# Later places for the samples' S and y in the tensor engine's order, y by channel in DRAM, the gating mask behind the scan's matrices, and a bf16 copy on GpSimd

### What is the reference?

```python
def ssm_branch(u, h0_re, h0_im, ...):                 # u: (nb, t, 512), 32 groups x 16 channels
    bu_re = jnp.einsum('gnc,btgc->btgn', bb_re, uf)   # S: inputs to 64 complex states per group
    ...
    p_re, p_im, h_re, h_im = lax.associative_scan(complex_affine_combine, (a_r, a_i, bu_re, bu_im), axis=1)
    ...
    y = (jnp.einsum('gcn,btgn->btgc', c_re, h_re) - jnp.einsum('gcn,btgn->btgc', c_im, h_im)
         + d_skip * uf).reshape(nb, t, SSM_WIDTH)
    z = jax.nn.gelu(y)
    out = z * jax.nn.sigmoid(z @ w_glu + b_glu)       # the GLU
    return out, h_re[:, -1], h_im[:, -1]

def gmlp_branch(u, v, ln_g, ln_b, w_s, b_s):
    vn = layer_norm(v, ln_g, ln_b)
    w = jnp.where(jnp.tril(...), w_s[:, :cl, :cl], 0) # the gating mask
    s = jnp.einsum('hts,bcshd->bcthd', w, vh) + ...   # chunks of 128 positions
    return u * s.reshape(nb, t, GMLP_WIDTH), vn

def token_mix(x, ...):
    proj = x @ w_in                                   # u, gmlp u and v, pool, gate logits
    y_a, y_b, y_c = ssm_branch(...), gmlp_branch(...), pool_branch(...)
    gates = sigmoid(proj[..., o4:] + b_gate)
    merged = gates_0 * (y_a @ w_br_ssm) + gates_1 * (y_b @ w_br_gmlp) + gates_2 * (y_c @ w_br_pool)
    return merged @ w_o, ...

def trunk_layer(x, ...):                              # called twice; prompts and samples each
    x1 = layer_norm(ALPHA * x + token_mix(x, ...))
    return layer_norm(ALPHA * x1 + conv_ffn(x1, ...))
```

### What does the change do?

PE does the samples' S after unit 0 rather than ahead of it, and the samples' y in two halves, ahead of the y of units 1 and 2; the DVE step that takes the samples' S goes behind unit 0's slots. PE does y of units 6 and 7 ahead of the second u projections 0 and 1. y of units 0 to 5 is written to DRAM by channel, in 16 transfers per unit instead of 2, and read back in 1 instead of 8. On DVE the gating mask comes behind `ssm_prep_dve`. The weights for the second u projection are asked for ahead of GpSimd's slot 18 instead of behind it. The bf16 copy of z goes from ScalarE (ACT) to GpSimd.

```diff
@@ -139,7 +139,8 @@
     o_v_s = dram("o_v_s", [L, 128, 256], "ExternalOutput")
     res = [dram(f"res{i}", [128, KC, NT], "Internal") for i in range(3)]
     us = nc.dram_tensor("us", [8, 512, 272], BF16, kind="Internal").ap()
-    ys = dram("ys", [8, 8, 128, 128], "Internal")
+    ys = dram("ys", [2, 8, 128, 128], "Internal")
+    yc_d = dram("yc_d", [6, 128, 8, 128], "Internal")
     yss = dram("yss", [32, 128, 16], "Internal")
 
     A = Arena(nc, st)
@@ -316,6 +317,7 @@
     ssm_scan = new("ssm_scan")
     ssm_evac = new("ssm_evac")
     ssm_mm = new("ssm_mm")
+    ssm_zb = new("ssm_zb")
     us_out = [new(f"us_out{i}") for i in range(4)]
     uss_out = new("uss_out")
     u_in = [new(f"u_in{i}") for i in range(2)]
@@ -652,6 +654,7 @@
 
     def ssm_ss_pe(l):
         us_in.wait_ge(pe, (l, "us"))
+        ssm_evac.wait_ge(pe, (l, "y", 0, 1))
         for gp in range(16):
             for ri in range(2):
                 for g2 in range(2):
@@ -665,11 +668,9 @@
         km_in.wait_ge(pe, (l, "km"))
         ssm_prep.wait_ge(pe, (l, "done"))
         ssm_scan.wait_ge(pe, (l, "H", n))
-        if n == 0:
-            ssm_scan.wait_ge(pe, (l, "hso"))
-        elif n == 2:
-            ssm_evac.wait_ge(pe, (l, "ys", 1))
-        else:
+        if n in (1, 2):
+            ssm_evac.wait_ge(pe, (l, "ys", n - 1, 1))
+        elif n > 0:
             ssm_evac.wait_ge(pe, (l, "y", n - 1, 1))
         for gq in range(4):
             gp = cc * 4 + gq
@@ -682,18 +683,21 @@
                                    start=False, stop=ri == 1)
         i_.then_inc(ssm_mm.h, ssm_mm.tick((l, "y", n)))
 
-    def ssm_ys_pe(l):
+    def ssm_ys_pe(l, h):
+
         ssm_scan.wait_ge(pe, (l, "Hsm"))
-        ssm_evac.wait_ge(pe, (l, "y", 1, 1))
-        for gp in range(16):
+        ssm_evac.wait_ge(pe, (l, "y", h, 1))
+        if h == 0:
+            ssm_scan.wait_ge(pe, (l, "hso"))
+        for gp in range(8 * h, 8 * h + 8):
             for g2 in range(2):
                 out = yspsum(g2)[:, gp, :]
-                h = slice(64 * g2, 64 * g2 + 64)
+                part = slice(64 * g2, 64 * g2 + 64)
                 pe.matmul(out, Km[:, gp, g2], U[:, 2 * gp + g2, 256:272], start=True, stop=False)
                 for ri in range(2):
-                    i_ = pe.matmul(out, CA[h, ri, gp, 1:9].rearrange("p d c -> p (d c)"), Hs[h, ri, gp, 128:144],
+                    i_ = pe.matmul(out, CA[part, ri, gp, 1:9].rearrange("p d c -> p (d c)"), Hs[part, ri, gp, 128:144],
                                    start=False, stop=ri == 1)
-        i_.then_inc(ssm_mm.h, ssm_mm.tick((l, "ys")))
+        i_.then_inc(ssm_mm.h, ssm_mm.tick((l, "ys", h)))
 
     def ssm_y_act(l, n):
         ssm_mm.wait_ge(act, (l, "y", n))
@@ -705,20 +709,27 @@
                 ys_out[g2].wait_ge(act, (l, n - 1))
             act.copy(yev[g2], ypsum(g2)).then_inc(ssm_evac.h, ssm_evac.tick((l, "y", n, g2)))
 
-    def ssm_ys_act(l):
-        ssm_mm.wait_ge(act, (l, "ys"))
+    def ssm_ys_act(l, h):
+        ssm_mm.wait_ge(act, (l, "ys", h))
         uss_out.wait_ge(act, (l, "us"))
         for g2 in range(2):
-            act.copy(yevs[:, g2], yspsum(g2)).then_inc(ssm_evac.h, ssm_evac.tick((l, "ys", g2)))
+            act.copy(yevs[:, g2, 8 * h:8 * h + 8], yspsum(g2)[:, 8 * h:8 * h + 8]).then_inc(
+                ssm_evac.h, ssm_evac.tick((l, "ys", h, g2)))
 
     def ssm_y_sp(l, n):
         for g2 in range(2):
             ssm_evac.wait_ge(sp, (l, "y", n, g2))
-            sp.dma_start(out=ys[n].rearrange("(q h) p j -> h p q j", h=2)[g2], in_=yev[g2]).then_inc(
+            if n < 6:
+                by_ch = yc_d[n].rearrange("(q h c) t j -> h t c q j", h=2, c=16)
+                for t in range(8):
+                    sp.dma_start(out=by_ch[g2, t], in_=yev[g2][16 * t:16 * t + 16]).then_inc(
+                        ys_out[g2].h, ys_out[g2].tick((l, n) if t == 7 else None, 16))
+                continue
+            sp.dma_start(out=ys[n - 6].rearrange("(q h) p j -> h p q j", h=2)[g2], in_=yev[g2]).then_inc(
                 ys_out[g2].h, ys_out[g2].tick((l, n), 16))
 
     def ssm_ys_sp(l):
-        ssm_evac.wait_ge(sp, (l, "ys", 1))
+        ssm_evac.wait_ge(sp, (l, "ys", 1, 1))
         for g2 in range(2):
             sp.dma_start(out=yss.rearrange("(q h) p j -> h p q j", h=2)[g2], in_=yevs[:, g2]).then_inc(
                 yss_out.h, yss_out.tick((l, "ys") if g2 else None, 16))
@@ -827,9 +838,13 @@
             ys_out[g2].wait_ge(sp, (l, n))
         if n >= 4:
             y_in[n % 4].wait_ge(sp, (l, n - 4))
+        if n < 6:
+            sp.dma_start(out=z[:, cc, :, hv * 128:hv * 128 + 128], in_=yc_d[n]).then_inc(
+                y_in[n % 4].h, y_in[n % 4].tick((l, n), 16))
+            return
         for gi in range(8):
             sp.dma_start(out=z[16 * gi:16 * gi + 16, cc, :, hv * 128:hv * 128 + 128],
-                         in_=ys[n, gi].rearrange("(t c) j -> c t j", c=16)).then_inc(
+                         in_=ys[n - 6, gi].rearrange("(t c) j -> c t j", c=16)).then_inc(
                 y_in[n % 4].h, y_in[n % 4].tick((l, n) if gi == 7 else None, 16))
 
     def ssm_ys_back(l):
@@ -864,7 +879,12 @@
         ssm_scan.wait_ge(act, (l, "z", n))
         o = z_of(z, n)
         act.activation(o, o, AF.Gelu_apprx_tanh).then_inc(ssm_evac.h, ssm_evac.tick((l, "z", n)))
-        ssm_evac.on(act, act.copy(z_of(zb, n), o), (l, "z", n)).then_inc(ssm_evac.h, ssm_evac.tick((l, "zb", n)))
+
+    def ssm_zb_pool(l, n):
+        ssm_evac.wait_ge(pool, (l, "z", n))
+        if n == 0:
+            ssm_mm.wait_ge(pool, (l, "y", 7))
+        pool.tensor_copy(z_of(zb, n), z_of(z, n)).then_inc(ssm_zb.h, ssm_zb.tick((l, "zb", n)))
 
     def glu_steps(hv):
 
@@ -876,7 +896,7 @@
 
     def ssm_glu_pe(l, hv):
         wglu_in.wait_ge(pe, (l, "wglu"))
-        ssm_evac.wait_ge(pe, (l, "zb", (3, 7, 8)[hv]))
+        ssm_zb.wait_ge(pe, (l, "zb", (3, 7, 8)[hv]))
         for q, (oc, s0, ns, j0, nj) in enumerate(glu_steps(hv)):
             r = GLU0[hv] + q
             if r >= 4:
@@ -1322,25 +1342,25 @@
             slot_proj_pe(l, t)
         ssm_k_pe(l)
         ssm_s_pe(l, 0)
-        ssm_ss_pe(l)
         for n in range(8):
             for i, t in enumerate(UNITS[n]):
                 slot_proj_pe(l, t)
                 if i == 1:
+                    if n in (1, 2):
+                        ssm_ys_pe(l, n - 1)
                     ssm_y_pe(l, n)
-                    if n == 1:
-                        ssm_ys_pe(l)
                 slot_map_pe(l, t)
                 if i == 0:
                     ssm_s_pe(l, n + 1)
+            if n == 0:
+                ssm_ss_pe(l)
             if n == 6:
                 ssm_s_pe(l, 7)
-                ssm_ur_pe(l, 0)
                 ssm_y_pe(l, 6)
             if n == 7:
-                ssm_ur_pe(l, 1)
+                ssm_ur_pe(l, 0)
                 ssm_y_pe(l, 7)
-        for n in range(2, 5):
+        for n in range(1, 5):
             ssm_ur_pe(l, n)
         ssm_glu_pe(l, 0)
         for n in range(5, 9):
@@ -1365,9 +1385,9 @@
             for i, t in enumerate(UNITS[n]):
                 slot_proj_act(l, t)
                 if i == 1:
+                    if n in (1, 2):
+                        ssm_ys_act(l, n - 1)
                     ssm_y_act(l, n)
-                    if n == 1:
-                        ssm_ys_act(l)
                 slot_map_act(l, t)
             if n >= 6:
                 ssm_y_act(l, n)
@@ -1384,17 +1404,18 @@
             merge_step_act(l, s)
 
     def mix_dve(l):
+        ssm_prep_dve(l)
         gmlp_mask_dve(l)
-        ssm_prep_dve(l)
         for t in range(UNITS[0][0]):
             slot_dve(l, t)
         for n in range(8):
             ssm_chain_dve(l, n)
             if n == 0:
                 ssm_first_h_dve(l)
-                ssm_last_h_dve(l)
             for t in UNITS[n]:
                 slot_dve(l, t)
+            if n == 0:
+                ssm_last_h_dve(l)
         for n in range(5):
             ssm_skip_dve(l, n)
         ssm_gate_dve(l, 0)
@@ -1419,13 +1440,16 @@
         ssm_mm.wait_ge(pool, (l, "us"))
         win_pool(l, "g", O1, O3, win_g)
         for t in range(LAST):
-            slot_pool(l, t)
             if t == NB + OFF:
                 gm_mm.wait_ge(pool, (l, "v", NB - 1))
                 win_pool(l, "r", 0, O1, win_r)
+            slot_pool(l, t)
         po_dve.wait_ge(pool, (l, "d", 3, 4))
         pool.dma_start(out=wglu, in_=w_glu[l]).then_inc(wglu_in.h, wglu_in.tick((l, "wglu"), 16))
-        merge_pool(l, range(KC))
+        merge_pool(l, (0,))
+        for n in range(9):
+            ssm_zb_pool(l, n)
+        merge_pool(l, range(1, KC))
         ssm_scan.wait_ge(pool, (l, "ya", 19))
 
     def wo_pool(l):
@@ -1442,10 +1466,10 @@
         pool_out_sp(l, 0)
         pool_past_sp(l, 1)
         ssm_y_sp(l, 1)
+        pool_out_sp(l, 1)
+        ssm_y_sp(l, 2)
         ssm_ys_sp(l)
         ssm_ys_back(l)
-        pool_out_sp(l, 1)
-        ssm_y_sp(l, 2)
```

### Where does the old version spend its time?

How to read it: one execution, slowest core, us unless ns; L and a number is a source line. 1 busy time by engine, 2 the same in 40 slices (tenths; PEclk the granted TensorE clock), 3 DMA queues, 4 the chain that set the end, 5 groups by cost and what they waited for, 6 DMA issues and landing times.

```text
span 2855.3 us, 35547 instructions; the slowest of 8 cores (2842.6 to 2855.3 us)
## 1 busy us (share of the span) xinstructions
PE 2125.7 (74%) x12255; PEld 1079.7 (38%) x12456; DVE 1721.1 (60%) x2555; ACT 1108.6 (39%) x1516; POOL 378.1 (13%) x470
## 2 busy tenths in 40 slices
PE   4474799986488687886745748999764986878876
PEld 2342344442233254443424423444322332534433
DVE  7678354436667546774558783544366675557736
ACT  2221432324465426552332214323244663256523
POOL 1256000001100010000102650000011000100001
PEclk9776899998699898998877768999986998999988
DMA  9656612332384214320173556113323842143202
GB/s 151 71 32 28 119 28 48 56 85 84 110 162 82 63 37 102 54 45 30 48 158 37 34 30 125 32 32 62 81 94 110 156 79 59 43 99 59 38 30 85
DMA packets 229680, 205.23 MB, mean 72 GB/s; under 512 B 121728, under 2 KB 183936, under 8 KB 226176
## 3 DMA queue, kind: packets, MB, share of 16 engines
q0 software_dynamic: 30512, 93.86, 20.7%
q1 hardware_dynamic: 198992, 109.09, 18.3%
HBM read 243.14 MB, written 52.42 MB: 104 GB/s over the span
## 4 chain that ended last, share of the span: by engine, by line
PE 46%; DVE 20%; issue 11%; ACT 10%; DMA 8%; SPq 3%; POOL 2%; DVEq 0%; ACTq 0%; POOLq 0%
PE psa L1718 13%; PE psa L1219 12%; PE psa L1747 10%; PE psa L1228 4%; DVE arena L1843 4%; ACT arena L1603 3%; DVE arena L741 3%; ACT arena L1777 3%; DVE arena L1853 2%; DMA arena<-xT 2%; ACT arena L1787 2%; DVE arena L346 2%; DVE arena L755 2%; DVE arena L1547 2%; SPq L831 2%
## 5 line engine op out<-in xcount | busy, mean ns | idle before, releaser
L1718 PE MATMUL psa<-arena 128*128 128x512 bf16 (+1 forms) x3448 | 666.0, 350 | 143.6 <-ACT arena L1777 137.1
L1843 DVE SCALAR_TENSOR_TENSOR arena<-arena 128x1184 f32<-128x1184 f32 (+1 forms) x352 | 465.7, 1365 | 210.1 <-ACT arena L1787 210.1
L1718 PEld LDWEIGHTS psa<-arena 128*128 128x128 bf16 x3520 | 316.2, 99 | 492.0 <-issue 175.8
L1747 PE MATMUL psa<-arena 128*128 128x512 bf16 (+2 forms) x2092 | 347.0, 327 | 80.1 <-DVE arena L1853 79.0
L1219 PE MATMUL psa<-arena 128*128 128x512 bf16 (+1 forms) x1886 | 386.3, 346 | 7.6 <-DVE arena L859 3.7
L1787 ACT ACTIVATE arena<-arena 128x1184 f32<-128x1184 f32 (+1 forms) x176 | 229.6, 1307 | 298.4 <-DVE arena L1832 163.0
L1528 DVE SCALAR_TENSOR_TENSOR arena<-arena,psa 128x512 f32<-128x512 f32 (+2 forms) x176 | 96.4, 557 | 371.8 <-PE psa L1747 210.7
L1591 ACT ACTIVATE arena<-arena 128x512 bf16<-128x512 f32 (+2 forms) x176 | 92.1, 531 | 518.8 <-DVE arena L1528 512.4
L1240 ACT ACTIVATE arena<-psa,arena 128x512 f32<-128x512 f32 (+1 forms) x240 | 149.5, 623 | 344.9 <-PE psa L1219 326.8
L1747 PEld LDWEIGHTS psa<-arena 128*128 128x128 bf16 x2112 | 186.6, 102 | 236.3 <-issue 91.0
L1219 PEld LDWEIGHTS psa<-arena 128*128 128x128 bf16 x1920 | 173.3, 98 | 187.3 <-issue 6.9
(11 more groups left out here) (146 smaller groups left out, 2333.4 us busy)
## 6 DMA issues: line engine op xcount, KB each, us to landing
arena<-w_up POOLq DMA_DIRECT2D x88, 512.0 KB, 5.1
res<-arena SPq DMA_DIRECT2D x44, 512.0 KB, 3.0
arena<-res SPq DMA_DIRECT2D x40, 512.0 KB, 6.3
arena<-w_m POOLq DMA_DIRECT2D x16, 1088.0 KB, 10.6
arena<-w_in POOLq DMA_DIRECT2D x8, 1024.0 KB, 16.9
ys<-arena SPq DMA_DIRECT2D x32, 256.0 KB, 6.0
arena<-ys SPq DMA_DIRECT2D x128, 64.0 KB, 2.5
arena<-xT SPq DMA_DIRECT2D x16, 512.0 KB, 8.0
```

Source lines behind the costliest of these rows:

```text
L1718: i_ = pe.matmul(out, wup[ui % 3][:, k, j, :], xb[:, k, c0:c0 + n], start=k == 0, stop=k == KC - 1)
L1747: i_ = pe.matmul(out, wdn[:, k, dc * 128:(dc + 1) * 128], rhs[:, k], start=k == 0, stop=k == NPAIR - 1)
L1843: step(dve.scalar_tensor_tensor(o, h[:, j, t:W + t], s_[:, c_:c_ + 1], o, ALU.mult, ALU.add), 1 if t == 2 else None)
```

### How long did it take before?

| | before |
|---|---|
| time of the profiled execution | 2856.33 us |
| its span, slowest core (all: 2842.6 to 2855.3 us) | 2855.3 us |
| PE busy | 2125.7 us (74%) |
| DVE busy | 1721.1 us (60%) |
| ACT busy | 1108.6 us (39%) |
| POOL (GpSimd) busy | 378.1 us (13%) |
| chain that ended last: PE, DVE, issue, ACT, DMA | 46%, 20%, 11%, 10%, 8% |

### Did it help?

The changed kernel took 2863.44 us, the median of 4 runs (2827.71 to 2942.88 us), beside 2869.31 us for the kernel before (4 runs). That is 32 us less (2869.31 x 0.0112), between 25 and 40 us by the interval.

What follows compares the result with a forecast made beforehand. No engine was taken as full in the mix: PE, DVE and transfers wait in fixed order; PE bounds the merge. 5 + 10 + 2 x 10 = 35 us gave 2836.55, with a little added 2839 us, range 2820 to 2862 us.

Steps and rivals of the forecast that it cites:

- Layer 0's front: Samples' S behind unit 0 frees PE and DVE; y of unit 0 still waits for its matrix: 5 of 11.3 us.
- Layer 1's front: With the mask last on DVE, the scan's matrices start about 10 us earlier, and all that follows too: 10 us.
- End of the scan: Both layers: z's first four units take 4 issues instead of 32, so z comes sooner: about 10 us less each.
- the first skip then waits for its projection: End of the scan: with z there early, the first skip waits for its projection, ending at 302.5 us or earlier.
- may cost one longer copy: Between skip and GLU: the GpSimd copy takes half the work from ScalarE, perhaps costing one longer copy; no size given.
- The way to the other side: 14 more stores per unit, 10.5 us of SyncE, delay ScalarE's eviction or z's loads: 42 us, about 2879 us; slower 0.07.

### Why was the prediction right, and where its reasons were not?

The forecast was 2839 us, 32.5 us less; measured were 32 us less by the ratio. That the two agree so closely is luck in part. The forecast's sum had 35 us: 5 in layer 0's front, 10 in layer 1's front and 10 at the end of the scan in each layer. The traces show 0.6, 8.8, 7.2 and 7.0 us there, and 3.9 us between S of unit 0 and y of unit 5 in layer 1, which the forecast put at nothing.

The main cause of the outcome is that SyncE, which issues all these transfers in order, has 4 of them to issue instead of 32 between the end of the gating branch and unit 6's store: the end of the scan, from y of unit 5 to the merge, became 7.2 and 7.0 us shorter in the two layers, and with y put back into its old form alone 8.0 and 6.0 us came back. The copy on GpSimd has a part in the same stretch: with it alone put back, 3.3 and 3.6 us came back. Put alone into the kernel before, y by channel shortened the stretch by only 2.8 and 1.4 us, though the time fell to a ratio of 0.9905 (0.9867 to 0.9942); its size by itself stays open. Next is the mask's place, 8.8 us in layer 1 (7.9 us came back with the mask alone put first), then the samples' work, some 4 us in layer 1.

- *Layer 0's front, 5 us for the samples' S moved behind unit 0.* The forecast was that the wait for the samples' u goes and that y of unit 0 then waits for its matrix. So it was: PE stood 20.9 us for that matrix. The size was wrong, since the next wait took nearly all of it: from S of unit 0 to y of unit 0 it is 39.2 instead of 41.0 us, and to y of unit 5 179.9 instead of 180.5 us. With the samples' S and y put back alone, S of unit 0 to y of unit 5 took 1.8 us more in layer 0, on the four cores whose clock there was as in the other runs, and 5.8 us more in layer 1. What gained in layer 1 is the samples' y in halves, as far as the stretches tell; S and y were not put back one by one. In one piece it stretched the gap from y of unit 1 to y of unit 2 to 34.2 us; in halves that gap is 27.1 us in both layers, and the one before it grew by 7.1 us in layer 0, which took all of it back, but by 2.7 us only in layer 1.
- *Layer 1's front, 10 us for the mask.* Right in mechanism and nearly in size: DVE's first step on the scan's matrices went from 12.0 to 1.5 us behind the start of the stage, and 8.8 us of these 10.5 reached S of unit 0.
- *End of the scan, 10 us in each layer.* The forecast had 4 issues instead of 32, z's first unit there early, and the first skip then waiting for its projection. The issues were right, 4.15 instead of 24.01 us on core 0; the size was too large (7.2 and 7.0), and the step "the first skip then waits for its projection" was wrong. The first skip waited for z's load (8.85 us on core 0) and moved by only 1.7 and 1.3 us against y of unit 5, and the projection's earlier weights and the new order of y and projection, put back together, changed nothing between z's first load and the merge (42.7 and 42.1 us instead of 42.1 and 42.3). What ended last was a chain through a queue: SyncE issues unit 6's store behind z's loads, ScalarE can't evict unit 7 before that store has left its buffer (it waited 22.06 us), and all gelus stand behind that eviction in ScalarE's order. The forecast also let z's loads begin when they had begun before. They began 9.0 and 8.6 us later against y of unit 5: the store of the gating branch's output o_v_s, which they wait for, was issued 2.8 and 2.9 us later and took some 6 us longer to land. So of the 17 us that the issues saved in each layer, unit 6's store gained only 8.3 and 8.2 us. Part of that was given back at once: from the store's issue to the first gelu it is now 9.4 and 8.8 us instead of 4.0 and 3.9. The four z loads of 512 KB are just ahead of it in the queue; that they are the reason is not shown.
- *The copy on GpSimd "may cost one longer copy".* It gained: gelu to GLU fell from 8.4 us to 5.8 and 5.9 us, and with the copy alone back on ScalarE the stretch was 3.3 and 3.6 us longer.
- *The way to the other side, 14 more stores of each unit in the path.* The 16 stores of unit 5 did delay the next transfer of that queue, but by 2.8 and 2.9 us (o_v_s issued 15.1 us behind y of unit 5 instead of 12.3 and 12.2); no stretch between units grew with them, since y of unit 1 to y of unit 5 is 116.4 and 116.2 us with the stores by channel alone, and 116.3 us before. The later start of z's loads is not shown to be theirs: with y back in its old form, without these stores, z's first load came even later (43.7 and 40.9 us behind y of unit 5, in the changed kernel 42.3 and 39.2, before 33.3 and 30.6).

The Trainium skill, "DMA: Bandwidth & Descriptors", section "Rules for kernel authors", advises to coalesce many small transfers into one large one. The trace agrees for the issues: 32 loads of 64 KB took SyncE 24.01 us to issue, 4 loads of 512 KB 4.15 us.

The parts do not add up. Undone one by one, the four give 14.0 us (y), 7.9 (mask), 9.5 (samples) and 6.9 (copy), 38 us, where the change took 28 us off the same stretches. Of the 11 us too much, some 7 lie at the end of the scan, where undoing y and the copy cost 20.9 us and only 14.2 had been gained, and 5 between S of unit 0 and y of unit 5, where the kernel with the samples' work put back is slower than the kernel before (183.6 and 164.8 instead of 180.5 and 162.9 us, in part by the lower clock of four cores); the mask makes up 1 us. The copy stands behind the gelus that wait for the store, so the two may share a wait; no run undoes both.

### What carries over to other kernels?

Find the last waiter of a stage by its order, not by its data: here the gelus waited for a store of another unit, through a queue that was busy issuing small loads. Where one engine issues all transfers in order, count issues ahead of what others wait for, and make the read that stands in the path the coarse one, paying with small writes where the queue is idle. Look also at what the first of these issues waits for: here it began some 9 us later and took back half of the gain. A wait taken out at the front of a fixed order is worth the distance to the next wait (0.6 us for the samples' S), and a wait on a load ahead of long work, as the mask's, can be worth nearly all of it (8.8 of 10.5 us).

### What did the runs show of the hardware that was not expected?

How long SyncE needs to issue loads of one form is not fixed. The 32 loads took 20.6 to 24.0 us in the kernel before (8 cores, both layers) and 14.9 to 16.6 us with y put back into its old form alone. In the kernel before itself the first 32 took 0.75 us each on core 0 and the next 16 0.47 us each, and a single issue can hold SyncE far longer: that of o_v_s took 4.99 us there and 11.27 us in the changed kernel.

```profile
273.59 4.99 SPq L1032 DMA_DIRECT2D o_v_s<-arena  x1
294.60 24.01 SPq L831 DMA_DIRECT2D arena<-ys  x32
...
319.83 7.57 SPq L831 DMA_DIRECT2D arena<-ys  x16
```

```profile
271.87 11.27 SPq L1052 DMA_DIRECT2D o_v_s<-arena  x1
```

What else is in flight differs too. These are the issues from 255 to 312 us on core 0, with the median us to landing, of the kernel before, of the one with y by channel alone, and of the changed kernel with y back in its old form:

```profile
arena<-w_in POOLq DMA_DIRECT2D x1, 1024.0 KB, 26.2
arena<-w_glu POOLq DMA_DIRECT2D x1, 512.0 KB, 26.5
o_v_s<-arena SPq DMA_DIRECT2D x1, 128.0 KB, 20.7
```

```profile
arena<-w_in POOLq DMA_DIRECT2D x1, 1024.0 KB, 13.1
arena<-w_glu POOLq DMA_DIRECT2D x1, 512.0 KB, 13.1
o_v_s<-arena SPq DMA_DIRECT2D x1, 128.0 KB, 29.3
```

```profile
arena<-w_in POOLq DMA_DIRECT2D x1, 1024.0 KB, 20.0
arena<-w_glu POOLq DMA_DIRECT2D x1, 512.0 KB, 22.6
o_v_s<-arena SPq DMA_DIRECT2D x1, 128.0 KB, 31.8
```

In the second the weights of GpSimd's queue land in half the time and SyncE's o_v_s 8.6 us later. It is so on all 8 cores and in both layers: w_in took 17.9 to 26.2 us before and 9.3 to 14.9 us with y by channel alone, o_v_s 13.5 to 21.7 and 22.9 to 31.5 us. The third shows that it is no plain exchange, since there both are slow on core 0, though w_in was asked for some 6 us sooner (on the odd cores w_in took some 10 us and w_glu 14.2 to 22.6 us, with o_v_s at 22.6 to 32.4 us); in the changed kernel they took 9.4 and 22.0 us on core 0. The Trainium skill, "DMA: Bandwidth & Descriptors", section "Issuing engines are not separate DMA queues", says that transfers of all issuing engines run on the same 16 DMA engines and interleave. The traces show the two queues' transfers in flight together, but no run here shows how they share the engines. Why the balance tips is not settled: from o_v_s's issue to the first z load it took 21 and 18.4 us before (33.3 - 12.3, 30.6 - 12.2), but 27.2 us in layer 0 of the changed kernel, 27.6 to 31.5 us there in the kernels with the copy back on ScalarE, with y by channel alone, and with y alone put back, and over 22 us in both layers of all seven other profiles. Only one profile of the kernel before was taken, so it can't be told whether the change did it.
